# Hybrid decoder block on eight cores: reordered prefix and first own tile, second set of LRU buffers, direct loads of every other FFN2 block

**Profile.** One profiled execution on the slowest core, in us unless ns is written; L12 is line 12 of the kernel. 1 busy time (PEld: TensorE's weight loads), 2 busy tenths in 40 slices (PEclk: granted clock), 3 DMA queues, 4 the chain that ended last, 5 costly groups with the idle time before them and its releaser, 6 DMA issues.

```text
span 1172.7 us, 16118 instructions; the slowest of 8 cores (1157.6 to 1172.7 us)
## 1 busy us (share of the span) xinstructions
PE 1038.6 (89%) x5021; PEld 470.2 (40%) x5120; DVE 511.9 (44%) x724; ACT 500.1 (43%) x798; POOL 443.7 (38%) x462
## 2 busy tenths in 40 slices
PE   3688778777969999999999999999999999979995
PEld 0233233333424444444444445444444544434442
DVE  2578878754335541432556224336552332430002
ACT  2477677554524553332445433334563323133201
POOL 1244553752312884302139741021497320316400
PEclk9898789898989999999999999999999999989998
DMA  8989897893695575338555743483576335458431
GB/s 183 264 160 187 113 223 97 151 175 106 115 163 127 118 148 194 126 126 295 145 109 119 170 171 116 156 284 108 144 148 176 130 123 195 131 106 142 181 108 72
DMA packets 23458, 178.95 MB, mean 153 GB/s; under 512 B 2800, under 2 KB 2928, under 8 KB 3952
## 3 DMA queue, kind: packets, MB, share of 16 engines
q0 software_dynamic: 6528, 61.35, 33.6%
q1 hardware_dynamic: 15696, 108.18, 27.4%
q10 hardware_dynamic: 1152, 8.39, 1.7%
HBM read 222.99 MB, written 31.46 MB: 217 GB/s over the span
## 4 chain that ended last, share of the span: by engine, by line
PE 71%; DMA 7%; ACT 6%; issue 6%; POOL 5%; DVE 3%; ACTq 0%; another core or an unknown queue 0%; DVEq 0%; SPq 0%; POOLq 0%
PE psF L708 19%; PE psF L695 15%; PE psP L578 11%; PE psP L587 8%; PE psF L686 4%; DMA sb_wring<-wblk 4%; PE psF L587 3%; DMA sb_wring<-scr 3%; PE psX L678 2%; PE psS L569 2%; PE psY L678 2%; PE psF L578 1%; DMA sb_R<-cstage 1%; ACT L753 1%; POOL sb_hid L1501 1%
## 5 line engine op out<-in xcount | busy, mean ns | idle before, releaser
L695 PE MATMUL psF<-sb_h,sb_wring 128*128 128x512 bf16 x999 | 237.4, 386 | 10.6 <-DVE sb_h L1169 3.9
L708 PE MATMUL psF<-sb_hid,sb_wring 128*128 128x512 bf16 x998 | 230.7, 379 | 1.4
L1575 POOL TENSOR_TENSOR sb_hid<-sb_rl 128x512 bf16<-128x512 f32 x128 | 142.6, 1115 | 180.1 <-ACT sb_rl L950 179.5
L578 PE MATMUL psP<-sb_h,sb_wring 128*128 128x512 bf16 x741 | 177.0, 387 | 16.4 <-DMA sb_wring<-wblk 9.7
L695 PEld LDWEIGHTS psF<-sb_h,sb_wring 128*128 128x128 bf16 x1024 | 100.7, 99 | 138.2 <-issue 28.9
L766 ACT ACTIVATE sb_sqb<-sb_x 128x512 bf16<-128x512 f32 x128 | 77.7, 626 | 174.2 <-DVE sb_x L1306 157.1
L587 PE MATMUL psP<-sb_wring,sb_h 128*128 128x512 bf16 x568 | 145.0, 399 | 5.9 <-DVE sb_R L1247 2.4
L950 ACT ACTIVATE sb_rl<-psF 128x512 f32<-128x512 f32 x128 | 76.3, 596 | 155.2 <-PE psF L695 131.7
L708 PEld LDWEIGHTS psF<-sb_hid,sb_wring 128*128 128x128 bf16 x1024 | 97.7, 98 | 110.8
L1306 DVE TENSOR_TENSOR sb_x<-psF,sb_x 128x512 f32<-128x512 f32 x64 | 44.1, 690 | 187.6 <-PE psF L708 140.4
L578 PEld LDWEIGHTS psP<-sb_h,sb_wring 128*128 128x128 bf16 x760 | 74.7, 99 | 106.9 <-issue 26.1
(11 more groups left out here) (168 smaller groups left out, 1254.7 us busy)
## 6 DMA issues: line engine op xcount, KB each, us to landing
sb_wring<-scr SPq DMA_DIRECT2D x85, 1024.0 KB, 5.1
sb_wring<-wblk POOLq DMA_DIRECT2D x35, 1024.0 KB, 10.0
scr<-wblk POOLq DMA_DIRECT2D x19, 1024.0 KB, 18.2
sb_x<-xt SPq DMA_DIRECT2D x12, 1024.0 KB, 11.7
outT<-sb_x ACTq DMA_DIRECT2D x8, 1024.0 KB, 4.4
scr<-sb_wring SPq DMA_DIRECT2D x3, 1024.0 KB, 21.5
sb_x<-xt POOLq DMA_DIRECT2D x2, 1280.0 KB, 7.6
sb_x<-xt POOLq DMA_DIRECT2D x2, 1024.0 KB, 11.6
```

The costliest lines, as they stand in the source:

```text
L578: ins = pe.matmul(out, lhsT=w3[:, c, cols], rhs=h1(st)[:, c, :], start=(c == 0), stop=(c == 7))
L695: ins = pe.matmul(out, lhsT=w3[:, c, (u % 4) * 128:(u % 4 + 1) * 128], rhs=H[1][:, c, :], start=(c == 0), stop=(c == 7))
L708: ins = pe.matmul(out, lhsT=w3[:, f, :], rhs=hid[:, f, :], start=(f == 0), stop=(f == 31))
L1575: p.tensor_tensor(out=hid[:, u, :], in0=rl[u % 2], in1=rl[u % 2], op=ALU.mult).then_inc(sems["p_hid"], 1)
```

**Timings so far.**

| | value |
|---|---|
| time, median of 3 (lowest to highest) | 1171.43 us (1170.88 to 1173.2) |
| profiled execution: its time, and span of its slowest core (core 0) | 1174.38 us, 1172.7 us |
| spans of the eight cores | 1157.6 to 1172.7 us |
| busy on core 0: TensorE / VectorE / ScalarE / GpSimd | 1038.6 / 511.9 / 500.1 / 443.7 us |
| chain that ended last, TensorE / DMA / ScalarE / GpSimd / VectorE | 71 / 7 / 6 / 5 / 3% |
| queues: cast by software / hardware, share of 16 DMA engines | 33.6% / 27.4% |

**Task.**

```python
h = rmsnorm(x, norm1_g[l])
xa, ga, q, k, v, gr, sa, sb = jnp.split(h @ w_in[l], offsets, axis=-1)
xa = causal_depthwise_conv(xa, conv_w[l], conv_b[l])
ya = jax.nn.gelu(ga) * rg_lru(xa, ...)          # a, u from tanh gates, then a scan along the sequence
q, k = rotary(q), rotary(k) * 64 ** -0.5        # 8 heads of 64
ret = headnorm(chunkwise_retention(q, k, v))    # chunks of 128, a state per head
yb = jax.nn.silu(gr) * ret
m = sigmoid(sa) * (ya @ w_branch_a[l]) + sigmoid(sb) * (yb @ w_branch_b[l])
x = x + m @ w_out[l]
x = x + jnp.square(jax.nn.relu(rmsnorm(x) @ w_ff1[l])) @ w_ff2[l]
# D_MODEL 1024, LRU and retention width 512, D_FF 4096; at the end rmsnorm(x)
```

**Patch.** The walk of TensorE and the lists of the other engines are rewritten for the prefix and for the first own tile. In a prefix tile all four xa come first, the decays and factors move into their own tile, and odd tiles take L2 and L3 from a second set of buffers. The state k·v of the prefix is accumulated in one PSUM bank over all four tiles and masked once, v is decayed by VectorE on its way out of PSUM (before: a copy on ScalarE, then a product on GpSimd), and the carry of the scan moves from GpSimd to VectorE. In the first own tile the retention of each chunk lies among the remaining projections. x of stage 0 comes in four parts of 512 KB, and the first three weight blocks are issued when the last part is in; the constants' stage comes after the first block. FFN2's blocks 22, 24, 26 and 28 are cast straight into the ring for each of the four tiles, and no longer once to scratch.

```diff
-SOFT = range(14, 22)
-PREFIX_CASTS = (2, 3, 3, 3)
+SOFT = tuple(range(14, 22)) + (22, 24, 26, 28)
+PREFIX_CASTS = (2, 2, 2, 3)
...
-    for st in range(NST):
+    for j in range(4):
+        do("xa", 0, j)
+    for t in range(4):
+        do("k", 0, t)
+        do("gate", 0, t)
+    do("v", 0, 0)
+    do("v", 0, 1)
+    stats("n1", 1, 0, 1)
+    do("v", 0, 2)
+    stats("n1", 1, 2, 3, 4)
+    do("v", 0, 3)
+    stats("n1", 1, 5, 6, 7)
+    for st in range(1, NST):
         do("xa", st, 0)
         do("xa", st, 1)
+        do("xa", st, 2)
+        stats("n1", st + 1, 0)
+        do("xa", st, 3)
+        stats("n1", st + 1, 1)
+        do("kvp", st - 1, 0)
         do("k", st, 0)
-        if st > 0:
-            do("kvp", st - 1, 0)
+        stats("n1", st + 1, 2, 3)
+        do("gate", st, 0)
         do("v", st, 0)
-        stats("n1", st + 1, 0, 1)
-        do("xa", st, 2)
-        do("xa", st, 3)
-        stats("n1", st + 1, 2)
         do("k", st, 1)
-        stats("n1", st + 1, 3, 4)
+        stats("n1", st + 1, 4, 5)
+        do("gate", st, 1)
         do("v", st, 1)
-        stats("n1", st + 1, 5, 6, 7)
+        stats("n1", st + 1, 6, 7)
+        do("gate", st, 2)
         do("k", st, 2)
-        do("gate", st, 0)
-        do("gate", st, 1)
+        do("gate", st, 3)
         do("v", st, 2)
-        do("gate", st, 2)
         do("k", st, 3)
-        do("gate", st, 3)
         do("v", st, 3)
     st = NST
...
-    do("xa", st, 0)
-    do("xa", st, 1)
+    for j in range(4):
+        do("xa", st, j)
+    do("kvp", st - 1, 0)
     do("k", st, 0)
-    do("kvp", st - 1, 0)
-    do("xa", st, 2)
-    do("xa", st, 3)
     do("q", st, 0)
-    do("k", st, 1)
     do("v", st, 0)
     do("gate", st, 0)
+    do("k", st, 1)
     do("q", st, 1)
     do("gate", st, 1)
     do("v", st, 1)
+    do("tq", st, 0)
     do("gate", st, 2)
     do("k", st, 2)
     do("gate", st, 3)
     do("q", st, 2)
+    do("sc", st, 0)
     do("v", st, 2)
+    do("tq", st, 1)
     do("k", st, 3)
+    do("okv", st, 0)
     do("q", st, 3)
+    do("sc", st, 1)
     do("v", st, 3)
-    do("tq", st, 0)
+    do("gr", st, 0)
+    do("okv", st, 1)
+    do("gr", st, 1)
+    do("tq", st, 2)
+    do("gr", st, 2)
+    do("sc", st, 2)
+    do("gr", st, 3)
     do("ga", st, 0)
+    do("okv", st, 2)
+    do("ty", st, 0)
     do("ga", st, 1)
-    do("sc", st, 0)
+    do("tq", st, 3)
     do("ga", st, 2)
+    do("sc", st, 3)
     do("ga", st, 3)
-    do("tq", st, 1)
-    for t in range(4):
-        do("gr", st, t)
-    do("sc", st, 1)
-    do("okv", st, 0)
+    do("ty", st, 1)
     do("sa", st, 0)
-    do("tq", st, 2)
+    do("okv", st, 3)
     do("sa", st, 1)
-    do("ty", st, 0)
-    do("sc", st, 2)
     do("sa", st, 2)
-    do("okv", st, 1)
-    do("sa", st, 3)
-    do("tq", st, 3)
-    do("sa", st, 4)
-    do("ty", st, 1)
-    do("sc", st, 3)
-    do("sa", st, 5)
-    do("okv", st, 2)
-    do("sa", st, 6)
     do("ty", st, 2)
+    for j in range(3, 7):
+        do("sa", st, j)
+    do("ty", st, 3)
     do("sa", st, 7)
-    do("okv", st, 3)
-    do("sb", st, 0)
-    do("sb", st, 1)
-    do("ty", st, 3)
-    do("sb", st, 2)
+    for j in range(3):
+        do("sb", st, j)
...
+    L2o = [R[:, i * T:(i + 1) * T] for i in (1, 2, 3, 4)]
+    L3o = [R[:, i * T:(i + 1) * T] for i in (5, 6)] + gg[0:2]
+    def lru2(st, j):
+        return L2o[j] if st < NST and st % 2 else lru(L2d, L22, st, j)
+    def lru3(st, j):
+        return L3o[j] if st < NST and st % 2 else lru(L3d, L32, st, j)
...
-    CAST_REST = [2, 1, 5, 6, 7, 8, 10, 9, 11, 12, 13] + list(range(22, 30))
+    CAST_REST = [2, 5, 1, 6, 7, 8, 10, 9, 11, 12, 13, 23, 25, 27, 29]
...
-            load_x(0)
+            for i in range(4):
+                part = slice(2 * i * T, (2 * i + 2) * T)
+                sync.dma_start(out=xbuf[0][:, part], in_=x_d[0][:, part]).then_inc(sems[f"l_h{i}"], 16)
             load_rotary(0)
+            q.wait_ge("l_s0", 16)
             sync.dma_start(out=stage, in_=cs_d).then_inc(sems["l_cs"], 16)
             q.wait_ge("l_s1", 16)
...
+            for s, b in enumerate((0, 3, 4)):
+                q.wait_ge(f"l_s{s}", 16)
+                sync.dma_start(out=scr[b], in_=wring[:, s, :]).then_inc(sems[f"l_c{b}"], 16)
...
-                                        stop=(t == 3))
+                        pe.matmul(KV[:, cols], lhsT=k_r[t][:, cols], rhs=v_t[t][:, cols], start=(st == 0 and j == 0 and t == 0),
+                                  stop=False)
+                        ins = pe.matmul(KV[:, cols], lhsT=q_r[t][:, cols], rhs=v_t[t][:, cols], start=False,
+                                        stop=(st == NST - 1 and j == 3 and t == 3))
...
             def prefix(st):
                 nx = st + 1
-                xa(st, 0)
-                if st > 0:
-                    decays(st - 1, 0)
-                xa(st, 1)
-                square("n1", nx, 0)
-                if st > 0:
-                    decays(st - 1, 1)
-                square("n1", nx, 1)
-                value(st, 0)
-                if st > 0:
-                    decays(st - 1, 2)
-                xa(st, 2)
-                square("n1", nx, 2)
-                if st > 0:
-                    decays(st - 1, 3)
-                xa(st, 3)
-                square("n1", nx, 3)
-                if st > 0:
+                if st == 0:
                     for j in range(4):
-                        factor(st - 1, j)
-                square("n1", nx, 4)
-                square("n1", nx, 5)
-                value(st, 1)
-                square("n1", nx, 6)
-                square("n1", nx, 7)
+                        xa(0, j)
+                    for j in range(4):
+                        gates(0, j)
+                    for c in range(8):
+                        square("n1", 1, c)
+                else:
+                    xa(st, 0)
+                    xa(st, 1)
+                    square("n1", nx, 0)
+                    xa(st, 2)
+                    square("n1", nx, 1)
+                    xa(st, 3)
+                    square("n1", nx, 2)
+                    square("n1", nx, 3)
+                    gates(st, 0)
+                    square("n1", nx, 4)
+                    square("n1", nx, 5)
+                    gates(st, 1)
+                    square("n1", nx, 6)
+                    square("n1", nx, 7)
+                    gates(st, 2)
+                    gates(st, 3)
                 norm("n1", nx)
-                gates(st, 0)
-                gates(st, 1)
-                value(st, 2)
-                gates(st, 2)
-                gates(st, 3)
-                value(st, 3)
+                for j in range(4):
+                    decays(st, j)
+                for j in range(4):
+                    factor(st, j)
...
+            def value_decayed(st, t):
+                n = 4 * st + t
+                q.wait_ge("pe_v", n + 1)
+                if st > 0:
+                    q.wait_ge("pe_kv", st)
+                v.tensor_tensor(out=heads(v_t[t]), in0=heads(psum(("v", st, t))),
+                                in1=kdecN[:, n, :].unsqueeze(2).broadcast_to([128, 8, 64]),
+                                op=ALU.mult).then_inc(sems["d_v"], 1)
+            def state_start():
+                q.wait_ge("pe_kv", NST)
                 q.wait_ge("p_cst", 4)
-                if i >= NST + 4:
-                    q.wait_ge("p_ya", 4 * ((i - NST) // 4) + 4)
+                v.tensor_tensor(out=st32, in0=KV.rearrange("p (j n) -> p j n", j=4),
+                                in1=maskbd.rearrange("p (j n) -> p j n", j=4),
+                                op=ALU.mult).then_inc(sems["d_st"], 1)
...
             def prefix(st):
+                for j in range(4):
+                    conv(st, j)
+                if st == 0:
+                    for t in range(4):
+                        rope("k", 0, t)
+                    for j in range(4):
+                        gated(0, j)
+                    for t in range(4):
+                        value_decayed(0, t)
+                    for c in range(8):
+                        apply_h("n1", 1, c)
+                else:
+                    for t in range(2):
+                        rope("k", st, t)
+                        value_decayed(st, t)
                     for j in range(4):
                         scan(st - 1, j)
+                    for j in range(4):
+                        carry(st - 1, j)
+                    for c in range(8):
+                        apply_h("n1", st + 1, c)
+                    rope("k", st, 2)
+                    value_decayed(st, 2)
+                    for j in range(4):
+                        gated(st, j)
+                    rope("k", st, 3)
+                    value_decayed(st, 3)
+            def first_main(st):
+                for j in range(4):
+                    conv(st, j)
+                state_start()
+                rope("k", st, 0)
+                rope("q", st, 0)
+                rope("k", st, 1)
```

(217 more changed lines are left out.)

182 lines of the change are left out of this document (64 added, 118 removed).

**After the run.** Change in run time: -1.0%.

The changed kernel takes 1160.53 us (median of 4, 1159.53 to 1162.5), against 1172.32 us for the kernel before in the same comparison: a ratio of 0.9898, 95% interval 0.9886 to 0.9909. That is faster by 1.0%, or 11.8 us, where 35 were forecast.

What follows compares the result with a forecast made beforehand. Up to 297 us chains between engines were taken to bound the kernel, then TensorE, so only the first part could give much. 1171.4 - 4 - 14 - 15 - 6 + 4 = 1136; predicted 1137 us, range 1117 to 1160.

Steps and rivals of the forecast that it cites:

- Head: Start of the kernel: weight blocks issued after x alone, not behind the constants' transfer, start about 4 us sooner: -4.
- Prefix: Four prefix tiles: second buffers and new order keep VectorE nearly gapless; a 38 us tile falls to 34 to 35: -14.
- First own tile: First own tile: with retention under the projections it takes 94 us instead of 109: -15.
- Fewer casts: Ahead of the merge: four casts fewer relieve DMA engines, and the 9.2 us wait for a scratch block shrinks: -6.
- direct FFN2 loads: In FFN2: sixteen direct loads replace sixteen reloads, issued behind GpSimd's retention work, so FFN2 may wait once or twice: +4.
- The way to the other side: Direct FFN2 loads come too late in each tile, saturated DMA engines hold the prefix's pace: 1180 us; chance of slower 0.07.

**Why the forecast of 1137 us was wrong, and the measured 1160.5 outside its range.**

The direction was right and the size three times too large. The forecast was 1137 us (1117 to 1160), 35 less than before, and the time is 11.8 us shorter (ratio 0.9898). The main cause of the small gain is the first own tile (the first of the four tiles that a core owns, up to the merge of its two branches): forecast 15 us shorter, it is 6.2 us longer (116.4 and 110.2 us, means of eight cores), which is 21 of the 24 us that are missing. The order of the lists inside the tile does that. With its old order alone put back, the tile took 108.8 us and the kernel 0.9849 of the time before; with the interleaving kept but short steps placed ahead of long blocks on three engines, 107.6 us and 0.9825.

1. **Head, forecast -4, for weight blocks that no longer wait for the transfer of the constants.** The first projection starts 3.3 us sooner (22.2 and 25.5 us), as argued. What failed here is that nothing was charged for it. The stage of constants moved behind the first weight block, and it holds the gate matrices: on core 0 the copies of them start at 37.95 us, TensorE stands 6.3 us ahead of the first gate, and then its next eight matmuls take 3.56 us and not 1.89. With the stage ahead of the weights again, the first projection comes at 26.3 us, but tile 0 takes 31.1 us and not 39.1, the merge starts 3.3 us earlier, and the ratio is 0.9849. So this part of the change loses time. In the kernel before it was not tried alone.

2. **Prefix, forecast -14, for a VectorE that works nearly without gaps.** Measured -13.7 (162.6 to 148.9 us), but that the sum came out is in good part luck. Tiles 1 to 3 gained 3.9 us each (from 40.5 to 36.6 us), tile 0 only 1.8, with the constants late. With them in time the prefix takes 141.2 us, 21 less than before. The forecast took the 38 us of the stretch that it read for the length of a tile; by the starts of the projections a tile was 40.5, and the changed one is 2 us over the 34 to 35 that it expected, so two errors cancelled. Nor is VectorE without gaps: its work was expected to rise to about 32 us in a tile, but in the third one on core 0 it fell from 31.9 to 29.9, and VectorE is idle for 6 of 35.9 us. TensorE's waits for ScalarE's squares in tiles 1 to 3 fell from 18.9 to 2.9 us and those for the gates of 6.9 us went; 15.2 us of waits for VectorE took the place of some. Which part of the rewriting brought this (the order, the second buffers, or the work moved between engines) was not taken apart.

3. **First own tile, forecast -15, for retention under the projections.** This is the step that failed. It took TensorE's 12.6 idle us in the second stretch of the old tile, its last 47 us, for room that retention would fill. It counted busy time and did not follow the lists. Each engine works its list in order, so a retention step of 0.3 to 1.3 us now waits for whatever LRU block stands ahead of it. The gelu that frees a bank stood behind a norm, four activations of decays and two table loads of 1.28 us each, and TensorE waited 7.1 us; the last state decay and, behind it, the gating of chunk 2 stood behind four LRU products on GpSimd, and TensorE waited 4.7 us for that chunk; two scans stood ahead of the last state addition on VectorE. Moving those short steps up, with no work removed, took 8.8 us off the tile. Most waits that long cost twice, because the matmuls behind them come at the lower clock: behind the 7.1 us eight took 3.57 us at a granted clock of 0.50, and not 1.89. Over the second half the granted clock was 0.82, and 0.90 in that second stretch of the old tile.
   Even so repaired, the tile is 2.6 us shorter than the old one and not 15. VectorE is busy for 47 of the 58 us of its first half, with the repair and without, and TensorE still waits some 3.5 us at a time for a scaled chunk. VectorE's work in the whole tile grew as well, on core 0 from 63.9 to 68.6 us. Whether another order would reach the 94 us of the forecast was not tried.

4. **Fewer casts, forecast -6, and direct FFN2 loads, forecast +4.** The forecast took all four of the dropped casts to lie ahead of the merge; three did, and one lay inside it. Behind the merge the changed kernel takes 3.6 us less (864.5 and 868.1). Waits for reloads from scratch went (9.2 us on core 0, 3.1 to 9.6 on the eight cores), and 7.0 us of waits for direct blocks in three tiles came on core 0 (3.7 to 7.5 on the eight). All of TensorE's waits for transfers there fell only from 7.4 to 6.2 us as a mean of the cores, so the two nearly cancel, and the rest of the 3.6 us stays open; up to 3 us of it can be the spread between single executions. What was missed is that the new own tile leans on fewer casts. With the four casts back, TensorE waited 14.2 us on one core for the block of ga, whose transfer took 39.5 us, four cores came to the merge at 300 to 308 us, and the ratio was 0.9996: all of the gain gone, and none of it behind the merge (864.8 us). In the kernel before, where the order differs, the same direct loads alone gave 0.9974 (0.9946 to 1.0001). So this part is small by itself and necessary with the lists of the change; the two do not add. With the repaired lists it was not tried.

5. **The way to the other side** (slower, at 1180, by late direct loads in FFN2 and a prefix held by the DMA engines) did not happen: the waits for direct blocks are some 2 to 3 us each, and the prefix moved.

With both repairs, constants first and short steps first, the kernel took 1146.5 us, the median of four, beside 1174.3 for the kernel before: 0.976 by the medians, 0.974 (0.9688 to 0.9793) by the comparison. That is 28 to 31 us less, where 35 were forecast. The forecast of 1137 was thus not far from what these two repairs of the order bring, and wrong for the lists as they are written.

**What to carry to other kernels.**

Idle time of an engine is room only for work that reaches it in time: when two chains are interleaved over in-order lists, follow each list and ask of every short step that frees a bank or feeds another engine what long block stands ahead of it. When a transfer is moved back to let another start, find the first reader of what it carries and price that wait as well; 4 us gained at the first projection cost 8 in the tile behind it. And parts of a change need not add: test them in the kernel they will live in, since the same four casts fewer were worth 0.3% in the old order, hardly clear of nothing, and 1.0% in the new.

**What the runs showed of the hardware.**

A VectorE product of one kind and shape took 0.68 us, or three times as long beside GpSimd's work. Both pairs below are in the changed kernel on core 0; GpSimd was idle from 159.5 to 179.8 us, and from 219.36 to 223.19 us it worked on SBUF operands, but for 0.5 us. First VectorE's timeline, then one line of GpSimd's:

```profile
173.47 1.28 DVE L1248 SCALAR_TENSOR_TENSOR sb_gg<-sb_gg,sb_hid 128x512 f32<-128x512 f32 x2
...
219.74 4.01 DVE L1248 SCALAR_TENSOR_TENSOR sb_hid<-sb_hid 128x512 f32<-128x512 f32 x2
```

```profile
221.14 1.05 POOL L1629 TENSOR_TENSOR sb_st<-sb_st,sb_ca 128x512 f32<-128x512 f32 x1
```

The Trainium skill, page "SBUF — State Buffer", section "SBUF: two separate sides", says that a VectorE operation with two SBUF inputs and a GpSimd operation that reads SBUF share a port pair, which whichever starts first holds for its whole instruction. The two pairs agree with that (0.68 us each with GpSimd idle, 2.0 beside it); no run here took it apart, and what moving the decay of v and the carry from GpSimd to VectorE did to such pairs was not measured.

TensorE ran at two levels of its granted clock. Behind the wait of 7.08 us, from 248.92 us on, eight matmuls took 3.57 us at a granted clock of 0.50; eight from 279.41 us on, in a busy stretch, took 1.89 us at 1.00. These are the levels of 1.2 and 2.4 GHz. A long wait of the own tile adds some 1.7 us in this way, but not every one: behind 3.69 us of waiting at 231.21 us eight matmuls took 1.89 us at 1.00.
